# The final norm inside the expert loop of a hybrid decoder layer, three slots behind

**Trace summary.** The page is one execution under the profiler, slowest core; times in us unless marked ns, Lnnn a source line. Parts: engine busy times, 40 slices in busy tenths (PEclk is TensorE's granted clock), DMA queues, the critical chain, the costliest instruction groups (busy, mean ns, idle before and its releaser), DMA issues. The chain is left out here.

```text
span 2064.3 us, 33035 instructions
## 1 busy us (share of the span) xinstructions
PE 1943.1 (94%) x9737; PEld 1618.9 (78%) x9738; DVE 1210.7 (59%) x1585; ACT 946.7 (46%) x1289; POOL 400.6 (19%) x500
## 2 busy tenths in 40 slices
PE   8999999999999998999999948999999999999990
PEld 6788888888888897888888836888888888888870
DVE  4643543543453463344444466788968687886855
ACT  4421331231331453233333225678867686776753
POOL 1220220220211001011111121122213131232223
PEclk9999999999999999999999968999999999999995
DMA  5524323322432442222222249899999899998967
GB/s 158 184 68 137 113 62 134 118 76 104 141 97 88 165 142 101 102 102 102 102 102 102 92 155 335 290 344 370 377 340 350 292 350 341 346 363 307 348 213 294
DMA packets 187073, 412.94 MB, mean 200 GB/s; under 512 B 16568, under 2 KB 95968, under 8 KB 186996
## 3 DMA queue, kind: packets, MB, share of 16 engines
q1 hardware_dynamic: 172420, 365.65, 48.8%
q0 software_dynamic: 13888, 44.70, 8.2%
q10 hardware_dynamic: 688, 1.57, 0.2%
HBM read 346.28 MB, written 66.36 MB: 200 GB/s over the span
## 5 line engine op out<-in xcount | busy, mean ns | idle before, releaser
L2488 DVE TENSOR_TENSOR gu_lo<-gu_raw,gu_hi 128x1024 fp32r<-128x1024 f32 x264 | 307.5, 1219 | 13.3 <-ACT gu_hi L2338 9.7
L2338 ACT ACTIVATE gu_hi<-gu_raw 128x1024 fp32r<-128x1024 f32 x264 | 264.3, 1052 | 19.5 <-PE moe_ps L112 14.3
L428 ACT ACTIVATE w_hi<-w_raw 128x1024 fp32r<-128x1024 f32 x82 | 86.9, 1060 | 312.6 <-PE mix_ps L112 229.0
L110 PE MATMUL moe_ps<-gu_hi,moe_xT_hi_A 128*128 128x512 f32 x552 | 221.9, 402 | 2.8 <-DVE moe_xT_lo_A L2515 2.6
L112 PE MATMUL moe_ps<-gu_hi,moe_xT_lo_A 128*128 128x512 f32 x552 | 217.9, 395 | 0.0
L111 PE MATMUL moe_ps<-gu_lo,moe_xT_hi_A 128*128 128x512 f32 x552 | 217.8, 395 | 0.0
L532 DVE TENSOR_TENSOR w_lo<-w_raw,w_hi 128x1024 fp32r<-128x1024 f32 x82 | 101.0, 1233 | 178.2 <-ACT w_hi L428 178.0
L110 PE MATMUL mix_ps<-hT_hi,w_hi 128*128 128x512 f32 x512 | 200.8, 392 | 1.0 <-issue 1.0
L111 PE MATMUL mix_ps<-hT_lo,w_hi 128*128 128x512 f32 x512 | 199.5, 390 | 0.0
L112 PE MATMUL mix_ps<-hT_hi,w_lo 128*128 128x512 f32 x512 | 199.4, 390 | 0.0
L2488 DVE TENSOR_TENSOR down_lo<-down_raw,down_hi 128x1024 fp32r<-128x1024 f32 x132 | 152.7, 1218 | 36.0 <-ACT down_hi L2338 36.0
(11 more groups left out here) (380 smaller groups left out, 4341.9 us busy)
## 6 DMA issues: line engine op xcount, KB each, us to landing
gu_raw<-in_w_gate_dram SPq DMA_DIRECT2D x136, 512.0 KB, 7.7
gu_raw<-in_w_up_dram SPq DMA_DIRECT2D x136, 512.0 KB, 8.4
down_raw<-in_w_down_dram SPq DMA_DIRECT2D x136, 512.0 KB, 6.9
w_raw<-in_w_in_dram SPq DMA_DIRECT2D x78, 512.0 KB, 3.8
late_rows<-zero_rows SPq DMA_DIRECT2D x17, 512.0 KB
xres<-in_x_dram SPq DMA_DIRECT2D x16, 512.0 KB, 3.4
x<-xres SPq DMA_DIRECT2D x16, 512.0 KB, 2.6
xa<-x SPq DMA_DIRECT2D x16, 512.0 KB, 4.3
```

The costliest lines, as they stand in the source:

```text
L110: pe.matmul(out, ahi, bhi, start=first, stop=False)
L428: act.activation(out, w_raw[:, u % 2], ACT.Copy).then_inc(hi_done, 1)
L2338: act.activation(hi_unit(u), raw_unit(b), ACT.Copy).then_inc(hi_done, 1)
L2488: dve.tensor_tensor(lo_unit(u), raw_unit(b), f32(hi_unit(u)), ALU.subtract).then_inc(lo_done, 1)
```

**Starting point.**

| what | us |
|---|---|
| time, median of 3 runs (lowest to highest) | 2066.98 (2065.66 to 2069.71) |
| the profiled execution's own time | 2066.09 |
| its span | 2064.3 |
| TensorE busy | 1943.1 (94%) |
| VectorE busy | 1210.7 (59%) |
| ScalarE busy | 946.7 (46%) |
| GpSimd busy | 400.6 (19%) |

**Task.**

```python
def rmsnorm(x, g):
    y = x * lax.rsqrt(jnp.mean(x * x, axis=-1, keepdims=True) + EPS)
    return y * g

def hierarchical_moe(h, ...):            # 4 groups of 8 experts, 2 experts of one group per token
    buf = jnp.zeros((cap, D_)).at[dest].set(xt[tok_sorted])        # rows sorted by expert
    def expert_block(args):
        xb, e = args
        return (jax.nn.silu(xb @ w_gate[e]) * (xb @ w_up[e])) @ w_down[e]
    y_assign = y_buf[dest] * g_sorted[:, None]
    return jnp.zeros((T, D_)).at[tok_sorted].add(y_assign)

x = x + hybrid_mixer(rmsnorm(x, g_mix), ...)
x = x + memory_cross_attention(rmsnorm(x, g_xattn), rmsnorm(mem, g_mem), ...)
x = x + hierarchical_moe(rmsnorm(x, g_ffn), ...)
return rmsnorm(x, g_final)               # 2048 rows of 1024, float32
```

**Change tried.** The lists of rows mark with 4096 every entry whose token comes again in a later slot. Each slot's lists exist twice, with the mark (`finals`) and without (`tokens`). In step i of the loop GpSimd makes all indices at the start, gathers the rows of slot i+1, stores the normed rows of slot i-4, fetches the rows of slot i-3, adds the results of slot i-2, and makes the roots of slot i-3; it waits for what has to land at the end. Fetches and stores with a marked index are dropped by the bounds check, so a row is fetched and stored only in the slot that finishes it. ScalarE squares the fetched rows and VectorE scales them within the step. `late_rows`, `row_owner` and the filling of `late_rows` with zeros are gone, as is the loading of whole tiles after the loop; the rows of the last two slots are fetched by their own indices. The experts of the router are now laid out group by group, so its bias takes one DMA where it took four.

```diff
-                pool.tensor_copy(entry[:, :, 0], token[:, bass.ds(j, 1)].broadcast_to((P, 2))).then_inc(token_set, 1)
-                wait_apart(pool, passed, (token_set, n1), (entry_done, snap(pool, j + 2)), (dest_done, snap(pool, j + 2)))
+                wait_apart(pool, passed, (entry_done, snap(pool, j + 2)), (dest_done, snap(pool, j + 2)))
+                pool.tensor_tensor(entry[:, :, 0], again[:], token[:, bass.ds(j, 1)].broadcast_to((P, 2)), ALU.add).then_inc(token_set, 1)
+                wait_apart(pool, passed, (token_set, n1))
...
+                for c in range(2):
+                    dve.tensor_scalar(again[:, c:c + 1], ids[:, c:c + 1], ids[:, 1 - c:2 - c], float(AGAIN), ALU.is_lt, ALU.mult)
...
-                for of, to in ((2, routed.tokens), (3, routed.gates)):
+                for of, to in ((2, routed.finals), (3, routed.gates)):
                     for b, n in enumerate((P, NARROW)):
                         copy(to[0:n].rearrange("p (s b) -> p b s", b=2)[:, b], bank[0:n, of, b * S1:(b + 1) * S1])
+                link(dve.tensor_scalar(routed.tokens[:], routed.finals[:], AGAIN - 1, None, ALU.bitwise_and))
...
-            sp.dma_start(gain[:], ins["g_final"].unsqueeze(0).broadcast_to((P, D))).then_inc(gain_in, 16)
-
-            def load_row(t):
-                sp.dma_start(final_row(t), x2[t * P:(t + 1) * P, :]).then_inc(row_in[t], 16)
-
-            blocks = Blocks(sp, plan)
-            wait_apart(sp, sp_passed, (y_free[0], last * 1))
-            wait_apart(sp, sp_passed, (y_free[1], blocks.before))
-            for t in range(BUFFERS):
-                wait_apart(sp, sp_passed, (lo_done, split(ahead, t)))
-                load_row(t)
-            wait_apart(sp, sp_passed, (gu_used, last * GU + GU))
-            for t in range(BUFFERS, TILES):
-                load_row(t)
-            for t in range(TILES):
-                sp.wait_ge(scaled, t + 1)
-                sp.dma_start(out[0, t * P:(t + 1) * P, :], final_row(t)).then_inc(row_out, 16)
-
 
...
-            def gather(slot, b, count):
-                pool.tensor_copy(index[b][:], routed.tokens[0:(P, NARROW)[b], bass.ds(slot * 2 + b, 1)]).then_inc(index_ready[b], 1)
-                wait_apart(pool, pool_passed, (index_ready[b], count))
+            rows_of = lambda tile, b: tile[0:(P, NARROW)[b], b:b + 1]
+            whole_out = out.rearrange("a s d -> (a s) d")
+
+            def indices(tile, lists, slot, done):
+                pool.tensor_copy(tile[:], lists[:, bass.ds(slot * 2, 2)]).then_inc(done, 1)
+
+            def gather(b):
                 pool.indirect_dma_start(out=tokens[b][:], out_offset=None, in_=h3[:, :],
-                                        in_offset=bass.IndirectOffsetOnAxis(ap=index[b][:, :1], axis=0)).then_inc(gathered[b], 16)
-
-            def add(slot, b, count):
-                pool.tensor_copy(out_index[b][:], routed.tokens[0:(P, NARROW)[b], bass.ds(slot * 2 + b, 1)]).then_inc(out_ready[b], 1)
-                wait_apart(pool, pool_passed, (out_ready[b], snap(pool, count)), (y_kept[b], snap(pool, count + 1)))
-                pool.indirect_dma_start(out=x2[:, :], out_offset=bass.IndirectOffsetOnAxis(ap=out_index[b][:, :1], axis=0),
-                                        in_=y_sb[b][:], in_offset=None, compute_op=ALU.add).then_inc(y_out[b], 16)
+                                        in_offset=bass.IndirectOffsetOnAxis(ap=rows_of(index, b), axis=0)).then_inc(gathered[b], 16)
+
+            def add(b, count):
+                wait_apart(pool, pool_passed, (y_kept[b], snap(pool, count + 1)))
+                pool.indirect_dma_start(out=x2[:, :], out_offset=bass.IndirectOffsetOnAxis(ap=rows_of(out_index, b), axis=0),
+                                        in_=y_sb[b], in_offset=None, compute_op=ALU.add).then_inc(y_out[b], 16)
 
             def added(b, count):
                 wait_apart(pool, pool_passed, (y_out[b], snap(pool, count * 16)))
                 pool.sem_inc(y_free[b], 1)
 
-            def add_slot(slot, after):
-
-                add(slot, 0, slot + 1)
+            def fetch(to, at, done):
+                pool.indirect_dma_start(out=to, out_offset=None, in_=x2[:, :],
+                                        in_offset=bass.IndirectOffsetOnAxis(ap=at, axis=0),
+                                        bounds_check=SEQ - 1, oob_is_err=False).then_inc(done, 16)
+
+            def store(of, at, done):
+                pool.indirect_dma_start(out=whole_out, out_offset=bass.IndirectOffsetOnAxis(ap=at, axis=0),
+                                        in_=of, in_offset=None, bounds_check=SEQ - 1, oob_is_err=False).then_inc(done, 16)
+
+            def store_final(slot, after):
+                wait_apart(pool, pool_passed, (final_scaled[0], snap(pool, slot + 1)))
+                store(final_to[0], rows_of(to_index, 0), final_stored[0])
                 with pool.If(after.had_b == 1):
-                    add(slot, 1, after.before)
+                    wait_apart(pool, pool_passed, (final_scaled[1], after.here))
+                    store(final_to[1], rows_of(to_index, 1), final_stored[1])
+
+            def freed_final(slot, after):
+                wait_apart(pool, pool_passed, (final_stored[0], snap(pool, slot * 16 + 16)))
+                pool.sem_inc(final_free[0], 1)
+                with pool.If(after.had_b == 1):
+                    wait_apart(pool, pool_passed, (final_stored[1], snap(pool, after.before * 16)))
+                    pool.sem_inc(final_free[1], 1)
+
+            def fetch_final(slot, after):
+                if not is_first(slot):
+                    wait_apart(pool, pool_passed, (final_scaled[0], slot))
+                fetch(final_from[0], rows_of(from_index, 0), final_in[0])
+                with pool.If(after.had_b == 1):
+                    wait_apart(pool, pool_passed, (final_scaled[1], after.before))
+                    fetch(final_from[1], rows_of(from_index, 1), final_in[1])
+
+            def root_final(slot, after):
+                n = snap(pool, slot + 1)
+                wait_apart(pool, pool_passed, (final_squared[0], n))
+                with pool.If(after.had_b == 1):
+                    wait_apart(pool, pool_passed, (final_squared[1], after.before))
+                pool.tensor_scalar(final_root[:], final_ss[:], 1.0 / D, EPS, ALU.mult, ALU.add).then_inc(final_mean, 1)
+                wait_apart(pool, pool_passed, (final_mean, n))
+                pool.tensor_tensor(final_root[:], final_root[:], half[:], ALU.pow).then_inc(final_rooted, 1)
+
+            def step(i, blocks=None):
+
+                done, fetched, stored = [
+                    (lambda slot: (slot, gone(pool, slot)))(earlier(pool, i, k)) if not isinstance(i, int) or i >= k else None
+                    for k in (2, FIRST_FINAL, FIRST_FINAL + 1)]
+                if blocks is not None:
+                    wait_apart(pool, pool_passed, (x_ps[0], i + 1))
+                    wait_apart(pool, pool_passed, (x_ps[1], blocks.next))
+                    indices(index, routed.tokens, i + 1, index_ready)
+                if stored:
+                    indices(to_index, routed.finals, stored[0], to_ready)
+                if fetched:
+                    indices(from_index, routed.finals, fetched[0], from_ready)
+                if done:
+                    indices(out_index, routed.tokens, done[0], out_ready)
+                if blocks is not None:
+                    wait_apart(pool, pool_passed, (index_ready, i + 1))
+                    gather(0)
+                    with pool.If(blocks.next_b == 1):
+                        gather(1)
+                if stored:
+                    wait_apart(pool, pool_passed, (to_ready, snap(pool, stored[0] + 1)))
+                    store_final(*stored)
+                if fetched:
+                    wait_apart(pool, pool_passed, (from_ready, snap(pool, fetched[0] + 1)))
+                    fetch_final(*fetched)
+                if done:
+                    slot, after = done
+                    wait_apart(pool, pool_passed, (out_ready, snap(pool, slot + 1)))
+                    add(0, slot + 1)
+                    with pool.If(after.had_b == 1):
+                        add(1, after.before)
+                if fetched:
+                    root_final(*fetched)
+                if done:
                     added(0, slot + 1)
-                    added(1, after.before)
-                with pool.Else():
-                    added(0, slot + 1)
-
-            def step(i, plan):
-
-                blocks = Blocks(pool, plan)
-                next_b, b_next = blocks.next_b, blocks.next
-                wait_apart(pool, pool_passed, (x_ps[0], i + 1))
-                gather(i + 1, 0, i + 1)
-                with pool.If(next_b == 1):
-                    wait_apart(pool, pool_passed, (x_ps[1], b_next))
-                    gather(i + 1, 1, b_next)
-                if not (isinstance(i, int) and i < 2):
```

(203 more changed lines are left out.)

156 lines of the change are left out of this document (68 added, 88 removed).

**Forecast.** TensorE was taken to bound the expert loop. A shorter tail gains 19 us and the loop pays back 5: 2067 - 19 + 5, 2053 us, 8 times in 10 between 2037 and 2067.

**Outcome.** The kernel now needs 5.9% more time.

| what | us |
|---|---|
| time after, median of 4 runs (lowest to highest) | 2186.08 (2183.06 to 2200.49) |
| time before, median of 4 runs | 2066.32 |
| ratio after to before | 1.0589, 95% interval 1.0574 to 1.0605 |
| the profiled execution's own time, and its span | 2183.06, 2181.4 |

The kernel is slower by 119.8 us; 2053 us was predicted, between 2037 and 2067.

A forecast was written before the change was run, and what follows sets the result against it.

The forecast's parts named there:

- The bytes fit.: Expert loop, DMA engines: the 2048 rows' fetch and store, 16.8 MB, add some 25 GB/s to 340 and fit.
- VectorE gets 1.2 us per slot and ScalarE 1.2; both have room on average.: Expert loop: added work per slot, twice that where the earlier slot had a narrow block; little room in wide-only slots.
- the 5 us that the prediction put on the whole loop: Expert loop: what it pays back of the gain, for added bytes, VectorE and ScalarE work and the delayed gather together.
- delays the gather by an estimated 5 us: Expert loop, GpSimd: it waits for the squares before it frees results and gathers again, an estimated 5 us later.
- The strongest way to the other side: Wide-only slots: late rows hold ScalarE's splits, TensorE starves 1 us in some 31 slots, 2079 us; slower in all 0.15.
- A short tail: After the loop: only four fetches and four scatters stay, the longest chain ends at 2045.6, 19 us gained.
- the add of the second-last slot's narrow result: Tail's first link: result ready at 2011.1, the add takes 2.3 us to issue and 8.4 to land, so 2022.
- the prediction had 34.5: Tail's chain from the narrow result, ready at 2011.1, through add, fetches, norm and scatters to the end at 2045.6.
- 8.1 was taken: Kernel's end: 8.1 us between the last scatter and the end, as in the kernel before.

**Why the prediction was wrong.**

The prediction said 14 us faster and the kernel was 120 us slower. The main cause: GpSimd works through one step per slot in program order, and the change put a store, a fetch and a wait for ScalarE's squares between one gather and the next, with the wait for the landed add kept. Its step became longer than a slot of TensorE. The gather came too late, TensorE waited 104.1 us for gathered rows (2.5 before), and its mean granted clock over 200 us of the loop fell from 1.00 to as low as 0.88, which made its own work 19.8 us longer. With the gather issued ahead of those waits, and every transfer and operation kept, the kernel took 2112.6 us: 73 of the 120 us were back.

- **"The bytes fit."** Held, as far as tested. With every byte moved and only the gather issued earlier 73 of the 120 us came back, and leaving all fetches and stores out of the changed kernel's loop brought back only 33, part of which is GpSimd's time to issue them. One more transfer of 256 KB per slot in the kernel before, about half of the change's traffic by the profile's count, cost 6 us. The price of all of it was not measured.
- **"VectorE gets 1.2 us per slot and ScalarE 1.2; both have room on average."** The sizes were right (1.28 us for a scaling, 1.25 for a square with its sum), and the room was there in the main, but not within the 5 us that the prediction put on the whole loop. With the gather first and the transfers left out, but squares and scalings kept, the kernel took 2072.2 us, 5 us above before, and its end was 10.7 us shorter, so the way to the last matmul was about 15 us longer. What of this is the added operations and what GpSimd's step isn't parted.
- **GpSimd waits for the squares before it gathers again, which "delays the gather by an estimated 5 us"; 5 us were put on everything in the loop.** This is the step that failed, the term of 5 us: the way to the last matmul became 121.8 us longer. The prediction saw the wait but took it as one delay against a slack. It closes a ring: the gather of a slot waits for squares and roots, those for ScalarE's copy of the turned rows, that for TensorE, and TensorE for the last gather. The parts of a ring add up to a period: from 1629.07 to 1677.44 us two steps took 48.4 us, 24.2 each, in which the chain holds an add that lands in 11.0 us in one step and a gather that lands in 9.3 us with the way over square and root in the other, and in each over 4 us of register work and the index copies. Over the loop a gather followed the last one after 26.3 us on average, and before after 21.9. The wait for the squares is only one side of the ring: with it alone taken away no time came back in the loop. The fetch and the store, each mostly 1.0 to 2.1 us to issue and standing ahead of the add, were not in the prediction's sum at all.
- **The strongest way to the other side, "the fetched rows land late, ScalarE stands in front of its splits, and TensorE starves", 31 us.** It was there too, as the next in line, but less because of the weights than because of GpSimd. With the gather first ScalarE stood 119.2 us for fetched rows and the kernel was 46.7 us above before; with the transfers also left out it was 4.7 above. The fetches landed in 7.8 us at the median, but GpSimd issued them only after the landing of the step before's add. That pair, 42 us, is a bound: it holds the late rows, GpSimd's time to issue, the bytes, and an end that is 6.8 us shorter (39.8 against 46.6).
- **A mechanism that wasn't foreseen: GpSimd is shut out while VectorE splits without a gap.** With three short gaps set into VectorE's run of seven splits per slot the changed kernel took 2162.2 us, 24 less. These parts overlap, and aren't to be summed: with the gather already first the gaps gave 8 to 10. Without them GpSimd's copy of two index words waited for the end of the whole run, 7.58 us of its 8.03; the next such copy took 0.18. The Trainium skill, "SBUF — State Buffer", section "Who interferes with whom", says that a VectorE instruction with two inputs in SBUF contends with a GpSimd instruction that reads SBUF, and that this contention is an exclusive lock; the trace agrees.
- **"A short tail", 19 us gained.** It gave 4.7 us: from the start of the last matmul to the end of the span 45.8 us (2135.61 to 2181.4) against 50.45. The prediction let the add of the second-last slot's narrow result start when that result was ready. It was ready at 2132.9, but GpSimd first waited for two fetches and then had a whole step to issue. The timeline of GpSimd there (start, us):

```profile
2130.14 0.95 POOL L2057 DMA_INDIRECT gu_raw<-x,fix_index  x1 [0.31 <-issue]
2137.20 0.18 POOL L2041 COPY final_to_index<-block_finals 128x2 uint32 x1 [6.11 <-issue]
...
2145.57 1.45 POOL L2049 DMA_INDIRECT x<-y_sb_and_final_B,out_index  x1 [0.30 <-issue]
...
2171.74 0.92 POOL L2062 DMA_INDIRECT out_dram<-gu_raw,fix_index  x1 [0.30 <-issue]
```

The add went 12.7 us after the result was ready, at 2145.57. From there to the end it took 35.8 us, and the prediction had 34.5, so the late start is nearly the whole miss of this term; the last scatter ended 8.7 us before the span's end, where 8.1 was taken.

What stays open: of the 73 us that the earlier gather gave back, how much belongs to the wait for the squares, to the landing of the add and to the register work wasn't parted. Taking the squares' wait away alone gave 7 us, no more than the noise, and issuing the add sooner, at the fetch's cost, lost 51. The register work was only read from the trace. The last 47 us, with the gather first, aren't parted either: late fetches, added operations and bytes are all in them.

**What to carry to other kernels.**

Work moved into a loop "because the engine has room" has to be checked against the in-order step of the engine that issues its transfers: write down that engine's whole step, with landings and register work, and compare its length with the slot. Where an engine both feeds the bound engine and waits for its consumers, issue the feed first and leave all waits behind it (73 us here); count a wait that depends on the fed engine as part of a period, not as a delay. That GpSimd was idle for 73 to 77% of the loop before said nothing here, since its time went in waits.

**What the runs showed of the hardware.**

- An unbroken run of seven splits on VectorE (two inputs in SBUF, 8.03 us) held a GpSimd copy for 7.58 us, and in the kernel with the transfers left out an indirect DMA's issue for 8.55 us, against 0.18 and 1.08 us otherwise. Short pauses in the run cut the copy to 1.99 us. At 1700.72 us a copy took 0.18 us beside a VectorE instruction with one of its inputs in PSUM.
- In each of the two steps of the chain GpSimd spent over 4 us on register work of the step's plan (1640.3 to 1644.9 us in the first), where the issue of an indirect DMA took mostly 1.0 to 2.6 us.
- The DMA engines moved 340 GB/s on average in the loop of before; 33 direct copies of 256 KB more, 8.65 MB, cost 6 us while nobody waited for them.
